# First half of the channels modulated in two quarters of 256, with its weights in half-block pieces

### Which function is being tuned?

```python
mod = c_act @ ada_w[l] + ada_b[l]
sh_a, sc_a, gt_a, sh_f, sc_f, gt_f = jnp.split(mod, 6, axis=-1)
u = modulate(rms_norm(x, norm_mix_g[l]), sh_a, sc_a)     # h * (1 + scale) + shift
x = x + gt_a[:, None, :] * mixer(u, w_in[l], ...)        # first step: proj = u @ w_in
u = modulate(rms_norm(x, norm_ffn_g[l]), sh_f, sc_f)
x = x + gt_f[:, None, :] * moe(u, router_w, router_b, w_gate_e[l], w_up_e[l], w_down_e[l])
return rms_norm(x, final_norm_g)
```

### What does the change do?

The first half's `ada_w` columns are fetched, summed and turned to columns as two quarters of 256 channels. A quarter's sums are done by TensorE in four strips of 32 rows, shift and scale side by side (`quarter_sums`, `quarter_columns`). The weights of blocks 0 to 2 arrive and are split as six pieces of half a block in the order quarter 0 of the three groups, quarter 1 of the three groups (`PIECES`). The sums of quarter 1 stand in TensorE's order at the start of the third piece, its columns in the middle of that piece. VectorE's accumulation for the second half (`ada(4)` to `ada(6)`) now stands behind all six pieces; the sums and columns of the second half stand inside the sixth piece, ahead of its second and of its fourth column group. For quarter 1 ScalarE makes `u_f32` in place of VectorE. The buffers of `first_ada` 4 and 5 are moved, so the load of block 3 doesn't wait for the accumulation any more, and GpSimd's clearing of `mod`, which now shares their place, waits for two of the three accumulations.

```diff
@@ -64,6 +64,8 @@
     for _h in range(_halves):
         BLOCKS.append((_g, _h * KB, _h == 0, _h == _halves - 1))
 LAST_BLOCK = {g: b for b, (g, _, _, end) in enumerate(BLOCKS) if end}
+QT = 2
+PIECES = [(_q, _g) for _q in range(KB // QT) for _g in range(EARLY)]
...
@@ -92,9 +94,7 @@
 ADA_AT = {s: ADA_FIRST + i for i, s in enumerate([12, 13, 14, 15, 17, 18, 19, 21, 22, 23, 25, 26, 27, 30, 33, 36])}
 
 
-FIRST = ([("ada", a) for a in range(4)] + [("w", 0), ("w", 1), ("ada", 4), ("w", 2), ("ada", 5), ("ada", 6), ("ada", 7),
-                                           ("w", 3)])
-STREAM = [item for item in FIRST if item[0] == "w"]
+STREAM = [("w", _b) for _b in range(RAW)]
...
@@ -167,7 +167,9 @@
         sig_ga = at("sig_ga", 112, [P, KT, T])
         acc_a = at("acc_a", 120, [P, 2, NB])
         ada_rows = at("ada_rows", 124, [P, 2, NB])
-        first_ada = [at(f"first_ada{a}", k, [P, 2, 2, NB]) for a, k in enumerate((96, 104, 112, 144, 72, 24, 164, 156))]
+        quarter_ada = [[at(f"quarter_ada{q}_{n}", k, [P, KB, 2, T]) for n, k in enumerate(kib)]
+                       for q, kib in enumerate(((96, 104), (112, 144)))]
+        first_ada = {a: at(f"first_ada{a}", k, [P, 2, 2, NB]) for a, k in ((4, 172), (5, 180), (6, 164), (7, 156))}
...
@@ -473,24 +493,21 @@
                 load(n % RSLOTS, n // (2 * NPART), n // 2 % NPART, n % 2)
 
...
-            for kind, n in FIRST:
-                if kind == "w" and n == 0:
-                    for k in range(KB):
-                        sp.dma_start(raw[0][:, k:k + 1, :], block_source((kind, 0))[:, k:k + 1, :]
-                                     ).then_inc(first_w[k] if k < KB - 1 else raw_loaded[0], 16)
-                elif kind == "w":
-                    if n == EARLY:
-                        sp.wait_ge(acc_done, 2)
-                    sp.dma_start(raw[n][:], block_source((kind, n))).then_inc(raw_loaded[n], 16)
-                else:
-                    if n == 6:
-                        after(sp, "x_ss")
-                    if n == 7:
-                        after(sp, "x_t")
-                    j, k = n // KB, 2 * (n % KB)
-                    for i in range(2):
-                        sp.dma_start(first_ada[n][:, i], ada_first[:, k + i, 0:2, j * NB:(j + 1) * NB]
-                                     ).then_inc(ada_landed[n], 16)
+            for n, (q, g) in enumerate(PIECES):
+                if g == 0:
+                    for h in range(2):
+                        for m in range(2):
+                            sp.dma_start(quarter_ada[q][h][:, :, m, :], ada_first[:, KB * h:KB * (h + 1), m, q * T:(q + 1) * T]
+                                         ).then_inc(ada_landed[2 * q + h], 16)
+                c = GROUP_LIST[g][1]
+                sp.dma_start(slab(raw, n), A["w_in"][0].rearrange("(k p) n -> p k n", p=P)[:, q * QT:(q + 1) * QT, c:c + NB]
+                             ).then_inc(first_w[n], 16)
+            for a in range(KB, ADA_FIRST):
+                if a == 6:
+                    after(sp, "x_ss", "x_t3")
+                for i in range(2):
+                    sp.dma_start(first_ada[a][:, i], ada_first[:, 2 * (a % KB) + i, 0:2, NB:D]).then_inc(ada_landed[a], 16)
...
@@ -577,7 +594,6 @@
                                     pattern=[[1, P]], channel_multiplier=-1).then_inc(consts_ready, 1)
 
             nc.gpsimd.iota(dist_i, pattern=[[-1, T]], base=P, channel_multiplier=1).then_inc(consts_ready, 1)
-            nc.gpsimd.memset(mod[:], 0.0).then_inc(acc_zero, 1)
 
...
@@ -587,8 +603,10 @@
                     nc.gpsimd.memset(pick_m[64 * h + 32 * m:64 * h + 32 * m + 1, m:m + 1], 1.0).then_inc(pick_ready, 1)
                     pool.wait_ge(pick_ready, 2 * m + h + 1)
 
-            pool.wait_ge(rows_summed, 4)
+            pool.wait_ge(rows_summed, 2)
             nc.gpsimd.memset(v_m[:, :, :, MD:MD + 1], 1.0).then_inc(ones_column, 1)
+            pool.wait_ge(acc_done, 2)
+            nc.gpsimd.memset(mod[:], 0.0).then_inc(acc_zero, 1)
             after(pool, "chan1")
...
@@ -629,29 +647,45 @@
             event(A_(st[:, 4:6], st[:, 2:4], ACT.Sqrt), "x_sqrt")
...
-                ins = A_(x_in[:, t, :], x_in[:, t, :], ACT.Copy, scale=st[:, 6 + t:7 + t])
-            event(ins, "x_norm")
-            after(act, "x_t")
-            for n in range(4):
-                ins = nc.scalar.copy(x_t[:, 2 * n:2 * n + 2, :], ps[4 + n][:].rearrange("p (c t) -> p c t", c=2))
-            event(ins, "x_up")
+                event(A_(x_in[:, t, :], x_in[:, t, :], ACT.Copy, scale=st[:, 6 + t:7 + t]), f"x_norm{t}")
+
+            def x_up(n):
+
+                after(act, f"x_t{n}")
+                event(nc.scalar.copy(x_t[:, 2 * n:2 * n + 2, :], ps[4 + n][:].rearrange("p (c t) -> p c t", c=2)), f"x_up{n}")
+
+            x_up(0)
+            for n, (q, g) in enumerate(PIECES):
+                act.wait_ge(first_w[n], 16)
+                if g:
+                    event(nc.scalar.copy(slab(hi, n), slab(raw, n)), f"hi_p{n}")
+                    if q == 0:
+                        for m in ((1,), (2, 3))[g - 1]:
+                            x_up(m)
+                    continue
+                for k in range(QT):
+                    event(nc.scalar.copy(slab(hi, n)[:, k, :], slab(raw, n)[:, k, :]), f"hi_p{n}_{k}")
+                after(act, f"chan_q{q}")
+                for k in range(QT):
+                    kk = QT * q + k
+                    event(A_(u_hi[:, kk, :], x_t[:, kk, :], ACT.Identity, scale=chan[:, 2, kk:kk + 1], bias=chan[:, 0, kk:kk + 1]),
+                          f"u_hi_q{q}_{k}")
+                    if q:
+                        event(A_(u_f32[:, kk, :], x_t[:, kk, :], ACT.Identity, scale=chan[:, 2, kk:kk + 1],
+                                 bias=chan[:, 0, kk:kk + 1]), f"u_f32_q{q}_{k}")
 
             def hi_tile(j, k):
 
...
@@ -999,10 +1030,42 @@
 
...
+            def quarter_rows(q):
+
+                dve.wait_ge(rows_summed, q + 1)
+                for m in range(2):
+                    cols = slice(m * T, (m + 1) * T)
+                    event(V.tensor_copy(ada_rows[:, q, cols], ps[quarter_bank(q)][:, cols]), f"row_q{q}_{m}")
+
+            def quarter_lo(n, k):
+
+                after(dve, f"hi_p{n}_{k}")
+                event(V.tensor_tensor(slab(lo, n)[:, k, :], slab(raw, n)[:, k, :], slab(hi, n)[:, k, :].bitcast(F32), ALU.subtract),
+                      f"lo_p{n}_{k}")
+
+            def quarter_chan(q):
+
+                after(dve, "vec", f"mod_q{q}")
+                cols = slice(QT * q, QT * (q + 1))
+                step(V.tensor_tensor(chan[:, 0:2, cols], ps[(1, 6)[q]][:, 0:2 * QT].rearrange("p (k a) -> p a k", a=2),
+                                     vec[:, 80:96].rearrange("p (a k) -> p a k", a=2)[:, :, cols], ALU.add))
+                event(V.scalar_tensor_tensor(out=chan[:, 2, cols], in0=chan[:, 1, cols], scalar=1.0,
+                                             in1=vec[:, 64 + QT * q:64 + QT * (q + 1)], op0=ALU.add, op1=ALU.mult), f"chan_q{q}")
+
+            def quarter_u(q, k):
+
+                kk = QT * q + k
+                if q == 0:
+                    after(dve, "x_up0", "chan_q0")
+                    event(V.tensor_scalar(u_f32[:, kk, :], x_t[:, kk, :], chan[:, 2, kk:kk + 1], chan[:, 0, kk:kk + 1],
+                                          ALU.mult, ALU.add), f"u_f32_q{q}_{k}")
+                after(dve, f"u_f32_q{q}_{k}", f"u_hi_q{q}_{k}")
+                event(V.tensor_tensor(u_lo[:, kk, :], u_f32[:, kk, :], u_hi[:, kk, :].bitcast(F32), ALU.subtract), f"u_lo_q{q}_{k}")
 
...
@@ -1041,17 +1104,25 @@
 
             after(dve, "vec_t")
             event(V.tensor_copy(vec[:], ps[0][:, 0:96]), "vec")
-            first_half(0, 2, 3)
-            split_lo(1)
-            ada(4)
-
-            for s in range(NBLK):
-                if s + AHEAD < NBLK and s not in (1, LAST_BLOCK[24]):
+            for n, (q, g) in enumerate(PIECES):
+                if g:
+                    after(dve, f"hi_p{n}")
+                    event(V.tensor_tensor(slab(lo, n), slab(raw, n), slab(hi, n).bitcast(F32), ALU.subtract), f"lo_p{n}")
+                    continue
+                quarter_rows(q)
+                quarter_lo(n, 0)
+                quarter_chan(q)
+                for k in range(QT):
+                    if k:
+                        quarter_lo(n, k)
+                    quarter_u(q, k)
+            for a in range(KB, ADA_FIRST - 1):
+                ada(a)
+            first_half(1, 6, 7)
+
...
@@ -1504,25 +1575,48 @@
...
 
+            def quarter_sums(q, h):
+
+                pe.wait_ge(ada_landed[2 * q + h], 32)
+                for i in range(KB):
+                    k = KB * h + i
+                    ins = mm(ps[quarter_bank(q)][32 * i:32 * i + 32, :], cs[:, k:k + 1].broadcast_to([P, 32]),
+                             quarter_ada[q][h][:, i].rearrange("p m n -> p (m n)"), start=(h == 0), stop=(h == 1), skip_group_check=True)
+                if h == 1:
```

(193 more changed lines are left out.)

### What did one profiled run look like?

How to read it: one execution, slowest core, us unless ns; L and a number is a source line. 1 busy time by engine, 2 the same in 40 slices (tenths; PEclk the granted TensorE clock), 3 DMA queues, 4 the chain that set the end, 5 groups by cost and what they waited for, 6 DMA issues and landing times.

```text
span 599.1 us, 8462 instructions
## 1 busy us (share of the span) xinstructions
PE 577.4 (96%) x3563; PEld 423.3 (71%) x3563; DVE 306.9 (51%) x461; ACT 238.7 (40%) x330; POOL 9.0 (2%) x23
## 2 busy tenths in 40 slices
PE   3999999999999999999999999999999999999995
PEld 0789988999998888999999988533534444353432
DVE  0679976766568966677546683712212130221204
ACT  5617658444454545764683334701111020111113
POOL 3001000000000000000000000000000000000000
PEclk9999999999999999999999999999999999999998
DMA  8999664785859947636558989399999999999992
GB/s 309 387 332 323 212 206 140 282 287 209 287 209 341 328 170 279 220 107 237 198 217 318 416 341 357 154 378 423 421 419 422 423 421 419 422 421 422 421 382 78
DMA packets 51577, 184.78 MB, mean 308 GB/s; under 512 B 3649, under 2 KB 3761, under 8 KB 37713
## 3 DMA queue, kind: packets, MB, share of 16 engines
q1 hardware_dynamic: 50706, 183.53, 79.7%
q10 hardware_dynamic: 704, 0.58, 0.3%
q0 software_dynamic: 128, 0.11, 0.1%
HBM read 183.16 MB, written 1.05 MB: 307 GB/s over the span
## 4 chain that ended last, share of the span: by engine, by line
PE 90%; DVE 3%; ACT 3%; DMA 1%; issue 1%; SPq 0%; ACTq 0%; DVEq 0%
PE ps L1576 30%; PE ps L1788 18%; PE ps L1598 16%; PE ps L1800 8%; PE ps L1834 3%; PE ps L1776 2%; DMA first_ada<-in_ada_w_dram 1%; PE ps L1810 1%; PE ps L1683 1%; PE ps L1698 1%; PE ps L1662 1%; PE ps L1494 1%; PE ps L1827 1%; DVE lo L953 1%; PE ps L1587 1%
## 5 line engine op out<-in xcount | busy, mean ns | idle before, releaser
L953 DVE TENSOR_TENSOR lo<-raw,hi 128x2048 fp32r<-128x2048 f32 (+1 forms) x51 | 114.2, 2248 | 41.2 <-ACT hi L613 40.8
L1576 PE MATMUL ps<-u_hi,hi 128*128 128x256 f32 x416 | 120.3, 289 | 0.7 <-DVE lo L953 0.7
L1576 PE MATMUL ps<-u_lo,hi 128*128 128x256 f32 x416 | 117.9, 283 | 0.0
L1576 PE MATMUL ps<-u_hi,lo 128*128 128x256 f32 x416 | 117.9, 283 | 0.0
L1788 PE MATMUL ps<-ring,xe_t 128*64 128x512 f32 x512 | 111.7, 593 | 0.0
L613 ACT CAST hi<-raw 128x2048 fp32r<-128x2048 f32 x50 | 94.9, 1908 | 36.0 <-PE ps L1576 25.5
L1788 PEld LDWEIGHTS ps<-ring,xe_t 128*64 128x64 f32 x512 | 36.5, 137 | 71.7 <-issue 71.4
L1576 PEld LDWEIGHTS ps<-u_hi,hi 128*128 128x128 f32 x416 | 79.8, 192 | 2.1 <-DVE lo L953 1.1
L1576 PEld LDWEIGHTS ps<-u_lo,hi 128*128 128x128 f32 x416 | 79.9, 192 | 0.2
L1576 PEld LDWEIGHTS ps<-u_hi,lo 128*128 128x128 f32 x416 | 79.9, 192 | 0.0
L1800 PE MATMUL ps<-ring,he_t 128*64 128x512 f32 x224 | 49.6, 596 | 0.0
(11 more groups left out here) (334 smaller groups left out, 837.0 us busy)
## 6 DMA issues: line engine op xcount, KB each, us to landing
raw<-in_w_in_dram SPq DMA_DIRECT2D x41, 1024.0 KB, 5.2
ring<-in_w_gate_e_dram SPq DMA_DIRECT2D x32, 1024.0 KB, 17.4
ring<-in_w_up_e_dram SPq DMA_DIRECT2D x32, 1024.0 KB, 16.0
ring<-in_w_down_e_dram SPq DMA_DIRECT2D x28, 1024.0 KB, 16.0
raw<-in_ada_w_dram SPq DMA_DIRECT2D x16, 1024.0 KB, 5.3
first_ada<-in_ada_w_dram SPq DMA_DIRECT2D x16, 512.0 KB, 11.8
raw<-in_w_branch_m_dram SPq DMA_DIRECT2D x4, 1024.0 KB, 5.5
raw<-in_w_out_dram SPq DMA_DIRECT2D x4, 1024.0 KB, 6.1
```

What stands on the lines that cost most here:

```text
L953: ins = V.tensor_tensor(lo[b % RING][:, tiles, :], src[:, tiles, :], hi[b % RING][:, tiles, :].bitcast(F32), ALU.subtract)
L1576: ins = mm(dst, w[:, k, cols], x[:, k0 + k, :], start=(first and c % 2 == 0 and k == 0 and n == 0), stop=(end and k == KB - 1 and n == 2), ...
```

### How long did it take before?

| | us |
|---|---|
| median of 3 runs (lowest to highest) | 603.99 (603.16 to 604.38) |
| profiled execution, its own time | 600.97 |
| profiled execution, span | 599.1 |
| TensorE matmul busy | 577.4 (96% of the span) |
| VectorE busy | 306.9 (51%) |
| ScalarE busy | 238.7 (40%) |
| TensorE busy in 0 to 10, 10 to 20 and 20 to 30 us | 0.38, 9.25 and 9.35 |
| VectorE busy in 20 to 40 us | 17.81 |

### What was predicted before the run?

TensorE's chain was taken to bound the kernel, so time moves with block 3's start: 4.9 us gained, then added sums, columns and a 3.8 us wait put it at 46.4 us, about 1.4 later. Forecast 605.4 us, range 602.6 to 608.2.

### What happened to the run time?

Change in run time: +0.89%.

| | before | changed |
|---|---|---|
| median, us (lowest to highest, 14 runs each) | 603.25 (600.94 to 605.92) | 609.3 (605.34 to 612.16) |
| ratio to before, 95% interval | | 1.0089 [1.0067, 1.0111] |
| profiled execution, own time / span, us | 600.97 / 599.1 | 609.72 / 607.9 |
| mean granted TensorE clock of the profiled execution | 0.997 | 0.984 |

The change makes the kernel slower, by 0.9% in the ratio and by 6.05 us in the medians. The two profiled executions lie 8.8 us apart, more than the medians: the kernel before was profiled in one of its quickest executions, and in the changed one the clock dips for a few us near 322 us, where 48 products take 7.35 us in place of 5.86. The trace of the kernel before has no such dip.

What follows compares the result with a forecast made beforehand.

Steps and rivals of the forecast that it cites:

- GpSimd's clearing of `mod`: Beside VectorE's accumulation for the second half: named as a reason why the slow side is wider, no size given.
- The first product earlier: Kernel start: quarter 0 needs only 2 MB of ada_w, so first product near 18.2 instead of 23.08 us, 4.9 us gained.
- VectorE late, TensorE waiting: Last piece before block 3: VectorE accumulates until 41.6 us, so TensorE waits some 3.8 us.
- The step that failed: the clock: At TensorE's wait in the last piece: nearly 4 us of waiting may also cost clock, no size given.
- the four terms: Accumulation's end to block 3: partition sums 0.84, two column groups 1.4, columns 0.8, first product 1.7 us; block 3 at 46.4.
- The slower fetch: Early ada_w loads: the experiments' rival blamed narrow pieces, with sums and columns between products, for the loss; no chance given.
- an accumulation that keeps ahead of TensorE: Before block 3: TensorE's own work alone would bring block 3 at 41.7 us, time 600.7; faster had chance 0.22.

### Why was the prediction right in direction and wrong in size?

**The main cause.** The changed kernel is 6.05 us slower (609.3 against 603.25 us) because VectorE's accumulation for the second half of the channels now comes last in VectorE's order and ends at 42.77 us. TensorE needs this result in the middle of the last of the six half-block pieces of weights, waits 1.45 us for the last piece of ada_w and 2.02 us for VectorE, and in that wait its granted clock falls from 1.00 to 0.50, where it stays until about 55.5 us in the profiled execution. With one of the three accumulated pieces given to TensorE instead, VectorE ended at 39.4 us, the clock held, block 3 (the first weight block that needs the second half) began at 45.07 us (before the change: 45.06) and the kernel took 602.81 us, 1.0008 [0.9985, 1.0030] of the time before the change.

**Wait and clock, apart.** With spare products put into the wait, and VectorE as late as in the changed kernel, the kernel took 605.2 us, 1.0034 [1.0015, 1.0053] of before. So of the 6.05 us about 4.1 hang on the clock, and about 2 on the wait itself (by the ratios, 3.3 and 2.1 of 5.4 us). At equal clock the wait looks a little larger: executions with a mean clock of 0.997 took 603.95 to 605.02 us with the spare products and 601.38 to 601.53 us in the kernel before, measured beside them: 2.4 to 3.6 us less. By the start of block 3: 45.06 us before, 47.69 with the spare products (2.6 us for the wait), 50.85 in the changed kernel (3.2 us more, of them 2.8 for the clock, as the accumulation also ended 0.35 us later in that execution); its 48 products then took 8.03 us in place of the 6.37 between 45.06 and 51.43 us before the change (1.7 us more).

**The first product earlier: right.** The prediction said 18.2 in place of 23.08 us; it came at 19.15, a gain of 3.9 us and not 4.9. Quarter 0's rows were summed at 15.43 us and not near 14.5: the second half of the sums stood in TensorE's order behind eight transposes of x and began at 14.34 us.

**VectorE late, TensorE waiting: right.** The prediction put the end of the accumulation at 41.6 us and TensorE's wait at 3.8 us. Measured were 42.77 us, and 1.45 + 2.02 = 3.5 us. The end of the accumulation missed its forecast by 1.2 us, nearly all of it inherited from the first product: quarter 1's columns ended at 29.45 us (forecast 28.4), and from there to the end of the accumulation it was 13.3 us (forecast 13.2). The prediction did not name the 1.45 us for the last piece of ada_w, which lie inside the wait for VectorE. GpSimd's clearing of `mod`, which the prediction named as a risk, cost nothing: the accumulation's steps took 1.28 to 1.29 us beside it as before it. Behind VectorE's late end stands mostly idle time, not added work: VectorE stood idle for 7.1 us between 22.8 and 33 us, waiting for quarter 1's sums, columns and casts, which TensorE reaches only behind two pieces of products. With these sums one piece earlier in TensorE's order, and no work changed, the accumulation ended at 40.45 us, block 3 began at 45.72, and the kernel took 604.9 us, 1.0023 [1.0002, 1.0045] of before.

**The step that failed: the clock.** The prediction said that a wait of nearly 4 us "may also cost clock", but its sum priced all that comes behind the wait at full clock. It put 4.8 us between the end of the accumulation and block 3 (0.84 for the partition sums, 1.4 for two column groups, 0.8 for the columns, 1.7 to the first product), so block 3 at 46.4 us. With spare products in the wait and the clock held, this stretch took 5.3 us (42.40 to 47.69). In the changed kernel the four terms were 1.92, 2.86, 1.51 and 1.74, together 8.0 us, and the products of block 3 were slow as well. So the time was forecast as 605.4 us with 608.2 as the upper end, and the median of 609.3 lies above the range. The forecast is near the 605.2 us that the kernel takes with spare products in the wait, but so close in part by luck: it added 1.4 us to the time before, where that kernel lies 2.1 us above it by the ratio, and in five of its ten executions the mean clock was still only 0.990 to 0.992.

The Trainium skill, "TensorE: Matmul & The Clock Gate", section "What's actually happening", says of this clock that "the default state is throttled, and activity releases the throttle", and in "HAM oscillation — how this bites in real kernels" that waiting for data between bursts of products brings the low state back. The fall agrees: the clock was 1.00 in 40 to 41 us and 0.50 in 42 to 43 us, with nothing on TensorE between 40.8 and 42.8 us. The return agrees less well with activity alone: TensorE was busy for 11.92 of the 13 us from 42 to 55, at 0.50 throughout.

**The slower fetch: real, not the cause.** The quarter's pieces of ada_w come in runs of 1 KB in place of 2 KB, and the DMA moved 370, 358 and 370 GB/s in 10 to 15, 15 to 20 and 20 to 25 us, against 387 in each before. The Trainium skill, "DMA: Bandwidth & Descriptors", section "Specifications", puts the smallest transfer for line rate at 512 B, by which runs of 1 KB would lose nothing; these stretches, which hold the weights' loads as well, went 4 to 7% below the rate of the 2 KB runs, and the measurement decides. No run has the length of the runs changed alone. How much of the 1 us by which the first product missed its forecast the fetch explains isn't shown: TensorE did not wait for the second half of quarter 0. The kernel with one accumulated piece moved has the same fetch, and no loss.

**Why the earlier start gains nothing even without the wait.** With one accumulated piece moved to TensorE the first product came at 18.54 us, 4.5 us ahead of the kernel before, and block 3 at the same time. Between the two stand 1.85 us of quarter 1's sums and 0.80 of its columns, which the kernel before had done ahead of its first product, 1.06 for the piece moved, and 0.9 us of waits, where the kernel before had 0.35: together 4.3 of the 4.5 us. For an accumulation that keeps ahead of TensorE the prediction put block 3 at 41.7 us; its own terms (46.4 less a wait of 3.8) give 42.6.

### What carries over to other kernels?

An earlier first product is worth what still shows at the next point where all engines meet: follow the other engines' orders up to that point, idle time included, before the gain is booked. Where a sum finds a new wait of some microseconds on TensorE, price what stands behind it at the lower clock too, as a case with its own weight. And if such a wait can't be removed, spare products in it can be worth more than half of the loss, here 4.1 of 6.05 us.

### What was not expected of the hardware?

In the profiled execution of the changed kernel the clock came back only at 55.5 us, after 12.7 us in which TensorE had been busy almost without a break (from 42.82 us). With the spare products, and with the sums of quarter 1 moved forward, a later fall lasted only about 3.4 us (48.4 to 51.8 us, and 46.4 to 49.9 us), with TensorE busy throughout. What set the longer return isn't shown by any run here.

Nor does it last so long each time. The fourteen executions of the changed kernel fall into two groups: eight of 609.12 to 612.16 us with a mean clock of 0.979 to 0.987, the profiled one among them, and six of 605.34 to 607.0 us with 0.989 to 0.992. The median lies at the edge of the larger group, and all six of the smaller one lie inside the range that was forecast. An estimate: 13.6 us at half clock take 0.011 from the mean of a span of 607.9 us, so 0.997, as in the profiled execution of the kernel before, would become 0.986; in the six executions the clock must have been low for a shorter time. No trace shows one of them.

The two shorter falls came behind a wait of only 0.93 us, with one wait of 0.70 us, or two of 0.91 and 0.51 us, in the eight us before it. The kernel before had the same wait (0.94 us) and none in the ten us ahead of it, the kernel with one piece moved had one of 0.35 us there, and in both the clock held. Which of these waits count is left open.

At the start of the kernel eight strip sums took 1.93 us at 10.34 us and 1.17 us at 14.26 us, although the profile has the granted clock at 1.00 from the start; whether that was the clock isn't shown.
